# 768 tokens multiplied as two pieces of 384 columns instead of 256 and 512, with 64-byte aligned operands

## The edit

Where 768 tokens are multiplied, the pieces at each k are now columns 0 to 383 and 384 to 767 in place of 0 to 255 and 256 to 767, each still with its three matmuls. The first goes to columns 128 to 511 of the first bank of a pair, the second to columns 0 to 383 of the second bank, so that the 768 sums lie side by side; VectorE and ScalarE then read context and latent tokens from there, the latter across the boundary of the banks. The two shift columns now lie behind the tokens and widen the last piece: 384 and 386, or 256 and 258. Products of 512 columns without shifts keep their one piece. The number of matmuls is the same.

The starts of the operand buffers and of their rows move as well. Before, `hidden` started at a multiple of 64 bytes with rows of 2048 or 3072 bytes; `normed` ended at the top of the memory rounded to 32 bytes, which put its start 32 bytes past a multiple of 64, with rows of 2048 bytes for latent tokens alone and of 3080 (770 columns) or 2056 (514 columns) with shifts. After it, all of these start at multiples of 64 bytes, and the rows are 784 or 528 columns long, 3136 or 2112 bytes. In one product VectorE scales 768 tokens with one instruction where it took two.

```diff
@@ -166,15 +166,34 @@
 
 
 
-def operand(pair, segs, k0=0):
-
-    return lambda k: [tuple(b[:, k0 + k, a:a + w] for b in pair) for a, w in segs]
+class Form:
+
+
+
+
+    def __init__(self, segs, cuts, base):
+        self.segs, self.cuts, self.base = segs, cuts, base
+        self.total = sum(w for _, w in segs)
+        self.at = [sum(w for _, w in segs[:p]) for p in range(len(segs))]
+
+    def operand(self, pair, k0=0, extra=0, first=0):
+        wide = [w + extra * (n == len(self.cuts) - 1) for n, (_, w) in enumerate(self.cuts)]
+        return lambda k: [tuple(b[:, k0 + k, first + a:first + a + w] for b in pair)
+                          for (a, _), w in zip(self.cuts, wide)]
+
+
+def form_of(segs, halves=False):
+    if sum(w for _, w in segs) == TOK:
+        return Form(segs, [(0, 384), (384, 384)], 128)
+    if halves:
+        return Form(segs, [(0, 256), (256, 256)], 256)
+    return Form(segs, [(0, SEQ)], 0)
 
 
 @contextmanager
 def split_pair(nc, name, tiles, tokens=TOK):
-    with nc.sbuf_tensor(unique(name + "_hi"), [P, tiles, tokens], F32R) as hi, \
-            nc.sbuf_tensor(unique(name + "_lo"), [P, tiles, tokens], F32R) as lo:
+    with nc.sbuf_tensor(unique(name + "_hi"), [P, tiles, tokens], F32R, align_bytes=LINE) as hi, \
+            nc.sbuf_tensor(unique(name + "_lo"), [P, tiles, tokens], F32R, align_bytes=LINE) as lo:
         yield hi, lo
 
 
@@ -377,8 +396,13 @@
     def buffer(self, name, shape, offset, dtype=F32):
         return self.nc.alloc_sbuf_tensor_at(unique(name), shape, dtype, offset=self.place + offset)
 
-    def bank(self, t, piece, w):
-        return self.banks[:, 2 * (t % 3) + piece, 0:w]
+    def slot(self, t, a, w):
+
+        return self.banks[:, 2 * (t % 3):2 * (t % 3) + 2].rearrange("p b c -> p (b c)")[:, a:a + w]
+
+    def outs(self, t, form, extra=0):
+        wide = [w + extra * (n == len(form.cuts) - 1) for n, (_, w) in enumerate(form.cuts)]
+        return [self.slot(t, form.base + a, w) for (a, _), w in zip(form.cuts, wide)]
 
     def room(self, pe, t):
         if t >= 3:
@@ -490,13 +514,13 @@
 class Normed:
 
 
-    def __init__(self, pair, pieces, gain):
-        self.pair, self.pieces, self.gain = pair, pieces, gain
-
-    def operand(self, extra=None):
-
-        wide = [w + 2 * (p == extra) for p, (_, w) in enumerate(self.pieces)]
-        return lambda k: [tuple(b[:, k, a:a + w] for b in self.pair) for (a, _), w in zip(self.pieces, wide)]
+    def __init__(self, pair, form, gain):
+        self.pair, self.form, self.gain = pair, form, gain
+        self.pieces = [(a, w) for a, (_, w) in zip(form.at, form.segs)]
+
+    def operand(self, extra=0):
+
+        return self.form.operand(self.pair, extra=extra)
 
 
 class Stage:
...
@@ -592,7 +617,7 @@
         Z = self.Z
         for j in range(self.n):
             Z.room(pe, self.t0 + j)
-            Z.R.products(pe, self.first + j, [Z.bank(self.t0 + j, p, w) for p, (_, w) in enumerate(self.segs)],
+            Z.R.products(pe, self.first + j, Z.outs(self.t0 + j, self.form),
                          self.rhs, (lambda k: self.after(pe, k)) if self.after and j == 0 else None)
 
 
@@ -643,7 +668,7 @@
             t = self.t0 + j
             dve.wait_ge(Z.R.product, self.first + j + 1)
             for p, (a, w) in enumerate(self.segs):
-                ps, x = Z.bank(t, p, w), self.x[:, j, a:a + w]
+                ps, x = Z.slot(t, self.form.base + self.form.at[p], w), self.x[:, j, a:a + w]
                 if self.scaled:
                     if j >= 2:
                         dve.wait_ge(Z.x_ready, self.x0 + j - 1)
...
@@ -784,17 +808,18 @@
             taps = self.conv[0].rearrange("p (n w) -> p n w", w=3)
             bias = self.conv[1].rearrange("p (n w) -> p n w", w=1)
             lo, span = self.bounds()
-            wide = self.H.pieces[self.extra][1]
+            base = self.H.form.base
+            shifts = base + self.total
             scale = lambda p: K["rstd"][:, self.H.tokens[p][0]:self.H.tokens[p][0] + self.H.tokens[p][1]]
             dve.wait_ge(Z.R.product, n + 1)
             if i == 0 and self.norm:
                 Z.R.rest(dve, n + 2)
                 self.norm.ready(dve)
-            dve.tensor_copy(self.col[:], Z.bank(t, self.extra, wide + 2)[:, wide:wide + 2])
+            dve.tensor_copy(self.col[:], Z.slot(t, shifts, 2))
             if t:
                 dve.wait_ge(Z.evacuated, t)
             for p, (at, w) in enumerate(self.H.padded):
-                last = dve.tensor_tensor(self.A[:, at:at + w], Z.bank(t, p, w), scale(p), ALU.mult)
+                last = dve.tensor_tensor(self.A[:, at:at + w], Z.slot(t, base + pieces[p][0], w), scale(p), ALU.mult)
             last.then_inc(Z.evacuated, 1)
             if i or not self.norm:
                 Z.R.rest(dve, n + 2)
@@ -814,16 +839,16 @@
             h = self.ht[:, i % 2]
             if i >= 2:
                 dve.wait_ge(Z.hidden_split, self.split0 + i - 1)
-            place = [sum(x for _, x in pieces[:p]) for p in range(len(pieces))]
-            for p, (_, w) in enumerate(pieces):
-                last = dve.tensor_tensor(h[:, place[p]:place[p] + w], Z.bank(t + 1, p, w), scale(p), ALU.mult)
+            a0 = self.H.tokens[0][0]
+            last = dve.tensor_tensor(h[:, 0:self.total], Z.slot(t + 1, base, self.total),
+                                     K["rstd"][:, a0:a0 + self.total], ALU.mult)
             last.then_inc(Z.halved, 1)
             dve.wait_ge(Z.halved, self.half0 + i + 1)
             dve.wait_ge(Z.silu_done, self.silu0 + i + 1)
             for p, (at, w) in enumerate(self.H.padded):
-                v = self.H.v[p]
-                last = dve.scalar_tensor_tensor(h[:, place[p]:place[p] + w], h[:, place[p]:place[p] + w],
-                                                Z.bank(t + 1, self.extra, wide + 2)[:, wide + v:wide + v + 1],
+                v, place = self.H.v[p], pieces[p][0]
+                last = dve.scalar_tensor_tensor(h[:, place:place + w], h[:, place:place + w],
+                                                Z.slot(t + 1, shifts + v, 1),
                                                 self.A[:, at:at + w], ALU.add, ALU.mult)
             last.then_inc(Z.evacuated, 1)
             Z.R.rest(dve, n + 3)
...
@@ -1086,8 +1111,8 @@
 class Plain(Stage):
 
 
-    def __init__(self, Z, tiles, rhs, segs, home):
-        self.Z, self.n, self.rhs, self.segs, self.home = Z, tiles, rhs, segs, home
+    def __init__(self, Z, tiles, rhs, form, home):
+        self.Z, self.n, self.rhs, self.form, self.home = Z, tiles, rhs, form, home
         self.first, self.t0 = Z.take_tiles(tiles)
 
     def sync(self, sp):
@@ -1098,15 +1123,14 @@
         Z = self.Z
         for j in range(self.n):
             Z.room(pe, self.t0 + j)
-            Z.R.products(pe, self.first + j, [Z.bank(self.t0 + j, p, w) for p, (_, w) in enumerate(self.segs)], self.rhs)
+            Z.R.products(pe, self.first + j, Z.outs(self.t0 + j, self.form), self.rhs)
 
     def scalar(self, act):
         Z = self.Z
         for j in range(self.n):
             act.wait_ge(Z.R.product, self.first + j + 1)
-            for p, (a, w) in enumerate(self.segs):
-                last = act.activation(self.home[:, j, a:a + w], Z.bank(self.t0 + j, p, w), ACT.Copy)
-            last.then_inc(Z.evacuated, 1)
+            act.activation(self.home[:, j], Z.slot(self.t0 + j, self.form.base, self.form.total),
+                           ACT.Copy).then_inc(Z.evacuated, 1)
             Z.R.high(act, self.first + j + 2)
 
     def vector(self, dve):
@@ -1403,7 +1427,7 @@
             size = int(np.prod(shape[1:])) * ROW
             if offset is None:
                 offset = at[0]
-                at[0] += -(-size // 32) * 32
+                at[0] += -(-size // LINE) * LINE
             b = Z.buffer(name, shape, offset, dtype)
             b_at[name] = offset
             return b
@@ -2723,10 +2747,12 @@
         norm_split(nc, K, part(0, lseg), H, 0, lseg, 3, 3 * P, lambda k, n: c("mla_q_norm")[:, k:k + 1])
         norm_split(nc, K, part(3, SEGS), H, 3, SEGS, 2, 2 * P, lambda k, n: c("mla_kv_norm")[:, k:k + 1])
         Z = Line(nc, K, R, 0)
-        Z.run(Plain(Z, 12, operand(H, lseg), [(0, SEQ)], q))
+        own = form_of(lseg)
+        Z.run(Plain(Z, 12, own.operand(H, first=CTX), own, q))
         head_norm_rope(nc, K, [(q[:, 8 + n], None) for n in range(4)] + [(kr[:, LAT], None)])
         Z = Line(nc, K, R, 0)
-        Z.run(Plain(Z, 8, operand(H, SEGS, 3), SEGS, kn))
+        both = form_of(SEGS)
+        Z.run(Plain(Z, 8, both.operand(H, 3), both, kn))
         with ExitStack() as c2:
             W = c2.enter_context(nc.sbuf_tensor(unique("w_v"), [P, 2, D], F32))
             Wh = c2.enter_context(nc.sbuf_tensor(unique("w_v_hi"), [P, 2, D], F32R))
@@ -2778,7 +2804,8 @@
 HY_T, OG_T, MQ_T, MK_T, MV_T = 0, 12, 16, 20, 24
 CONSTS = ["ident", "ones", "ones64", "swap", "le", "ge", "gt", "lt", "mask_f", "mask_b"]
 ROW = 4
-ROOM = 776
+ROOM = 784
```

(55 more changed lines are left out.)

## The program it belongs to

```python
def conv_ffn(h, w_up, conv_w, conv_b, w_down):
    g, u = jnp.split(h @ w_up, 2, axis=-1)
    g = dwconv(g, conv_w) + conv_b
    return (jax.nn.silu(g) * u) @ w_down
...
    for layer in range(DEPTH):
        ...
        h_lat = rmsnorm(x_lat, norm_mix[layer]) * (1 + sc1) + sh1
        h_ctx = rmsnorm(x_ctx, norm_mix[layer]) * (1 + csc1) + csh1
        if layer % 2 == 0:
            y_ctx, y_lat = hyena_mlstm_mixer(h_ctx, h_lat, ...)
        else:
            y_ctx, y_lat = mla_mixer(h_ctx, h_lat, not last, ...)
        x_lat = x_lat + g1 * y_lat
        x_lat = x_lat + g2 * conv_ffn(rmsnorm(x_lat, norm_ffn[layer]) * (1 + sc2) + sh2, *ffn_p[layer])
        if not last:
            x_ctx = x_ctx + cg1 * y_ctx
            x_ctx = x_ctx + cg2 * conv_ffn(rmsnorm(x_ctx, norm_ffn[layer]) * (1 + csc2) + csh2, *ffn_p[layer])
```

## Baseline

| | |
|---|---|
| time, median of three | 3526.96 us |
| the profiled execution: its span | 3522.0 us |
| TensorE matmuls busy | 3216.1 us (91%), 16222 of them |
| TensorE weight loads busy | 2564.5 us (73%) |
| VectorE busy | 1865.2 us (53%) |
| ScalarE busy | 1111.9 us (32%) |
| GpSimd busy | 100.9 us (3%) |
| matmuls of normed by L122 (all forms) | 2672, and as many by L123 and by L125 |
| matmuls of normed by L1532 | 304, and as many by L1533 and by L1534 |
| matmuls of hidden by L122 | 880, of which 704 are 512 wide and 176 are 256 wide |

### Its profile

How to read it: one execution, slowest core, us unless ns; L and a number is a source line. 1 busy time by engine, 2 the same in 40 slices (tenths; PEclk the granted TensorE clock), 3 DMA queues, 4 the chain that set the end, 5 groups by cost and what they waited for, 6 DMA issues and landing times. The chain is left out here.

```text
span 3522.0 us, 40239 instructions
## 1 busy us (share of the span) xinstructions
PE 3216.1 (91%) x16222; PEld 2564.5 (73%) x16222; DVE 1865.2 (53%) x2909; ACT 1111.9 (32%) x1672; POOL 100.9 (3%) x78
## 2 busy tenths in 40 slices
PE   7989999999799999699784869999999779999998
PEld 5667888876578888588562438888888654489897
DVE  5745766757457777564465325542554223356464
ACT  4433322334433222333251013221222233333232
POOL 0030000000310000000000010000000000000000
PEclk9988999999889999899896889999999889999999
DMA  3100544411005554211000021221122110032222
GB/s 119 48 25 31 191 149 163 159 66 50 25 25 185 187 173 163 74 66 60 30 1 22 38 78 60 66 66 59 62 69 81 34 54 1 1 114 95 92 93 87
DMA packets 74228, 278.43 MB, mean 79 GB/s; under 512 B 7899, under 2 KB 12507, under 8 KB 72636
## 3 DMA queue, kind: packets, MB, share of 16 engines
q1 hardware_dynamic: 74044, 275.87, 23.5%
HBM read 267.45 MB, written 8.39 MB: 78 GB/s over the span
## 5 line engine op out<-in xcount | busy, mean ns | idle before, releaser
L122 PE MATMUL banks<-normed_hi,weights_hi 128*128 128x258 f32 (+2 forms) x2672 | 866.5, 340 | 27.8 <-DVE normed_lo L971 27.8
L123 PE MATMUL banks<-normed_lo,weights_hi 128*128 128x258 f32 (+2 forms) x2672 | 891.1, 339 | 0.0
L104 ACT ACTIVATE weights_hi<-weights_raw 128x1024 fp32r<-128x1024 f32 (+3 forms) x365 | 395.8, 1084 | 1289.4 <-PE banks L125 1237.7
L125 PE MATMUL banks<-normed_hi,weights_lo 128*128 128x258 f32 (+2 forms) x2672 | 744.9, 339 | 0.0
L110 DVE TENSOR_TENSOR weights_lo<-weights_raw,weights_hi 128x1024 fp32r<-128x1024 f32 (+3 forms) x365 | 460.3, 1261 | 170.2 <-ACT weights_hi L104 166.7
L122 PEld LDWEIGHTS banks<-normed_hi,weights_hi 128*128 128x128 f32 x2672 | 506.2, 189 | 60.6 <-DVE normed_lo L971 28.4
L123 PEld LDWEIGHTS banks<-normed_lo,weights_hi 128*128 128x128 f32 x2672 | 505.1, 189 | 59.4
L125 PEld LDWEIGHTS banks<-normed_hi,weights_lo 128*128 128x128 f32 x2672 | 479.3, 189 | 89.4
L123 PE MATMUL banks<-hidden_lo,weights_hi 128*128 128x512 f32 (+1 forms) x880 | 325.2, 370 | 0.0
L122 PE MATMUL banks<-hidden_hi,weights_hi 128*128 128x512 f32 (+1 forms) x880 | 317.0, 369 | 0.0
L125 PE MATMUL banks<-hidden_hi,weights_lo 128*128 128x512 f32 (+1 forms) x880 | 294.0, 366 | 0.0
(11 more groups left out here) (359 smaller groups left out, 4247.0 us busy)
## 6 DMA issues: line engine op xcount, KB each, us to landing
weights_raw<-in_w_up SPq DMA_DIRECT2D x176, 512.0 KB, 3.5
ada_tiles<-in_ada SPq DMA_DIRECT2D x96, 512.0 KB, 3.6
weights_raw<-in_w_down SPq DMA_DIRECT2D x64, 704.0 KB, 4.0
weights_raw<-in_w_in SPq DMA_DIRECT2D x67, 512.0 KB, 3.5
weights_raw<-in_w_out SPq DMA_DIRECT2D x32, 512.0 KB, 3.4
x_kept<-x SPq DMA_DIRECT2D x2, 3072.0 KB, 10.9
x<-x_kept SPq DMA_DIRECT2D x1, 3072.0 KB, 10.2
weights_raw<-in_mla_down SPq DMA_DIRECT2D x6, 512.0 KB, 3.4
```

The lines of the kernel that those rows point to most:

```text
L104: act.activation(self.hi[:, n % 2, 0:w], self.raw[:, n % 2, 0:w], ACT.Copy).then_inc(self.high_ready, 1)
L122: pe.matmul(out, self.hi[:, s, m], xh, start=k == 0, stop=False)
L123: pe.matmul(out, self.hi[:, s, m], xl, start=False, stop=False)
L125: mm = pe.matmul(out, self.lo[:, s, m], xh, start=False, stop=k == kt - 1)
```

## Forecast, written ahead of the run

The prediction took TensorE's gapless matmuls, start to start, as the bound. Alignment's 13 us and the 768-token steps' 10 us made 23 us off 3527: 3504 us expected, between 3486 and 3522.

## Measured

The kernel needs nearly the same time, 0.48% less.

The changed kernel took 3506.49 us, the median of six executions (3499.93 to 3513.91); the kernel before, now in six executions (three more than the 3526.96 us rested on), 3524.09 us (3518.61 to 3529.61). The ratio is 0.9952, with a 95% interval of 0.9936 to 0.9968: 17.6 us or about 0.5% faster. The profiled execution spans 3511.7 us.

What follows compares the result with a forecast made beforehand.

Steps and rivals of the forecast that it cites:

- What bounds it: Where the change acts, TensorE's matmuls run without a gap; start-to-start distance is paid in full, VectorE and ScalarE off the path.
- Alignment is worth 6.7 ns a matmul: 512-column matmuls on normed, 0.2333 us each, were to reach the 0.2267 us of those on hidden.
- How many steps have it: Products of latent tokens alone: 1336 - 984 = 352 steps of three 512-column matmuls; the first projections another 304.
- The term for alignment: Latent-token products and first projections on normed: 656 x 3 x 6.7 ns = 13 us less.
- A step of 768 tokens falls to 1.04 us: 984 steps of 258 and 512 columns, 1.054 us each, were to take 1.04 as two 384-column pieces: 10 us less.
- The split worth nothing on the activations without shift columns (hidden and mixed): In the products of hidden and mixed, the split itself should be worth nothing.
- where 1 had been allowed: Aligned rows in the last network's halves and the attention's operands may give 1 us.
- The slower side: 384-wide matmuls cost 0.465 ns per column, like 258-wide: 0.02 us more over 984 + 240 steps, 3539 us; chance of slower 0.05.

## Looking back

### Why the forecast of 3504 us was right, with two of its terms wrong

**The main cause.** The kernel became 17.6 us faster because the rows of normed now start on multiples of 64 bytes. Where only the 512 latent tokens are multiplied (rows of 2048 bytes in both kernels, so that the start alone moved), the distance between two matmuls fell from 233 to 227 ns, a step of three from 0.700 to 0.680 us, and TensorE has no gap there to absorb it: the four stretches of this kind, 704 steps, took 13.9 us less. By the same means the first projections of layers 1 and 2 gave about 2 us and the last feed-forward network's products of 256 and 258 columns 2.6. With the new addresses and the old pieces the kernel took 3509.5 us against 3521.6 before, with the latent stretches again 13.9 us shorter; with the new pieces and the old addresses it took 3523.1 and they were as long as before, no gain (ratio 1.0013, interval 0.9999 to 1.0028). And it works in reverse: when in the changed kernel the buffer of the hidden activations was moved by 32 bytes, its steps went from 0.680 to 0.700 us, 10.5 us over 528 steps, while those on normed stayed. Laid side by side in the two traces, the stretches of matmuls named above and the 768-token ones took 20 us less in all, some 3 of them by the clock; the 17.6 us of the medians have the clock in the rest of the program in them as well.

**What bounds it, right.** The forecast took TensorE as the bound, the distance from start to start as the price, and the work of VectorE and ScalarE as off the path. TensorE's matmuls ran without a gap in these stretches in both kernels, and VectorE's 96 fewer instructions bought nothing: with the new addresses alone VectorE still had its old 2909, and the latent stretches were as short as in the changed kernel.

**Alignment is worth 6.7 ns a matmul, right for streams of 512-wide matmuls.** It was read from two streams of the same form in one trace, on normed at 0.2333 us and on hidden at 0.2267, and it held to the nanosecond. Beside 258-wide matmuls it did not: with the new addresses and the old pieces the 512-wide ones there took 232 to 235 ns on average, on aligned rows too. The Trainium skill, page "TensorE: Matmul & The Clock Gate", section "Wait — 56ns, not 53.3ns?", gives the distance at full clock as the columns over 2.4 GHz plus about 2.5 ns, 215.7 ns at 512 columns, measured on bf16. These fp32r matmuls measured 227 ns on aligned rows, 13 ns above the 213 ns of their columns, and 233 on the others. The measurement decides here: the surplus is five times that on aligned rows and eight times on the others, so it depends on the address.

**How many steps have it, wrong.** The forecast subtracted all 984 matmuls of 258 columns from the 1336 of 512 and got 352 latent steps. But 352 of the 984 belong to the last network, where the partner is 256 wide, and only 632 stand beside one of 512. There are 704 latent steps. The term for alignment, 13 us, measured about 16: 13.9 on the latent steps, for which 7 had been counted, and about 2 on the projections, counted in full at 6. The profiles show the projections 3.2 us shorter, but with the old addresses they were 3.3 us shorter too (389.7 us), with less time at half clock. Where their matmuls follow one another at full clock they took 197.5 us before, 195.6 in the changed kernel and 197.5 with the old addresses.

**A step of 768 tokens falls to 1.04 us, wrong.** The forecast interpolated between 258- and 512-wide matmuls and expected 10 us less over 984 steps (its own 1.054 and 1.04 give 13 to 14 us; it rounded them down). The step went from 1.054 to 1.060 us, 3.7 us more over 632 steps; the stretches grew by only 1.9, as they opened with 3.2 us less at half clock. The interpolation itself was good: steps of two 384-wide pieces on hidden take 1.040 us, and normed without the shift columns 1.044. What it left out was the two shift columns at the end of the second piece. They cost 16 ns a step where two columns in three matmuls stream in 2.5 ns; with them left out of these products the kernel took 3493.6 us, some 13 us less than the changed kernel, of which the steps account for 10. Nor does the old split escape: aligned, 258 and 512 columns took 1.057 us.

**The split worth nothing on the activations without shift columns (hidden and mixed), nearly.** It gave 2.1 us.

**How close, and why.** The errors went opposite ways: 16 in place of 13, a loss of 1.9 in place of a gain of 10, and 2.6 and 2.1 from the last network and from hidden and mixed, where 1 had been allowed and not added in. The forecast gain was 23 us and the measured one 17.6. The time of 3506.5 us came within 3 us of the forecast because it was counted from 3527 us, and six executions put the kernel before at 3524. The range of 3486 to 3522 us held the time, but that 3504 came so close is in part luck. The slower side, a 384-wide matmul as dear per column as a 258-wide one (1.074 us a step by the forecast; 6 x 384 x 0.465 ns is 1.071), did not come: 1.060 is a little over half way to it from the forecast 1.04, and only where the shift columns are.

**What stays open.** That a start off a multiple of 64 bytes costs is shown in both directions. How it costs is not. A charge for each further 64-byte unit that a read touches fits the aligned and unaligned 512-wide steps and roughly the shift columns, but it fails three times: with the low part alone 4 bytes off, all three matmuls of a step slowed (0.713 and 0.700 us, where 0.687 was expected); 384 and 386 columns on the old addresses took 1.059 us where 1.08 was expected; and with everything aligned, 258 and 512 columns took 1.057 where 1.037 was expected. Nor is it shown that 64 bytes is the multiple that counts: only starts 32 and 4 bytes off were tried. Why two columns cost 16 ns a step is likewise open.

Also open is why the clock in the attention is lower with the change. The attention took 185 us in both profiled executions of the changed kernel and in the one with alignment alone, 181.6 with the low part moved and with the shift columns left out, and 174 to 175 in the kernel before, with the old addresses and with hidden moved. That is one profiled execution for each kernel but the changed one, which has two; a change of timing ahead of the attention may have a part in it, but no run separates that.

### What to carry to other kernels

Where TensorE runs without gaps, put the start of every row that fp32r matmuls stream from on a multiple of 64 bytes, the row length included, in all the buffers of a step: here it was 3% of each 512-wide matmul for some padding, in streams of one width. Where 258- and 512-wide matmuls alternate, it gave nothing here. Look in the trace for the same form of matmul on two buffers, and compare the distance from start to start, not the duration. And before a count is multiplied by a saving, ask which partner each form stands beside: forms of one line can belong to several stages.

### What the runs showed of the hardware

- fp32r matmuls of 128 x 128 weights follow each other at 227 ns with 512 columns and 173 ns with 384 when all rows are aligned, and near 119 ns with 256 and 258 by turns: 12 to 13 ns above the time of their columns at 2.4 GHz, at each of the widths.
- One matmul in three whose rows start 4 bytes off slows its two neighbours as well, to 236 and 240 ns (itself 237) in one stretch and all three to 233 in another with the same addresses. So the distance does not depend on a matmul's own addresses alone; whether on the matmuls around it or on how the stream began, no run shows. Likewise the steps of 256 and 512 columns on hidden, which neither moved nor has shift columns, took 1.047 us in the kernel before and 1.053 in the one with alignment alone.
- Twenty executions of the kernel before on one chip ran from 3514.8 to 3531.6 us, the fastest at a mean granted clock of 0.949 and the slowest at 0.944. That is as much as the change is worth, so in the total it takes several executions of each kernel to see it, while the step times of one trace show it at once.
